# A hybrid attention block on eight cores: shared key-value weights loaded and multiplied while the tokens still arrive

## The chip, the cores and the metric

One Trainium2 chip, all eight of its cores, one program. The metric is the device time of one execution in microseconds, taken on the slowest core. Core c computes the 128 output rows of token block c; it gets all 1024 tokens, rolled so that its own block is always block 7.

## The reference

One layer of a hybrid block, cut to what the change touches and feeds:

```python
h = rmsnorm(x, norm_mix_pre)                       # mean of squares over the 1024 features
proj = h @ w_in                                    # (1024 tokens) x (1024 x 3060)
(g_q, g_k, g_v, g_lr, g_r, d_q, d_k, d_v, i_q, i_k, i_w) = split(proj)
g_log = log_sigmoid(g_lr @ gla_gate_w2 + gla_gate_b) / 16      # gates of the linear attention
i_q = rope(i_q); i_k = rope(layernorm(i_k))                    # 4 indexer heads of 64
score = sum_h i_w[h] * relu(i_q[h] @ i_k.T)                    # one score per query and key
sel = top_k(score, 256)                                        # the keys that each query sees
dsa = softmax(q @ k[sel].T) @ v[sel]                           # one shared key and value of 128
gla = chunked linear attention with g_log, gated by silu(g_r)
x = x + rmsnorm(concat(gla, dsa) @ w_out)
x = x + rmsnorm(relu(rmsnorm(x) @ w_ff1)**2 @ w_ff2)
```

## The kernel before

The program is written by hand, engine by engine; the order on each engine is the order of the code, and semaphores alone tie the engines together. Every product is made of three matmuls on rounded halves: `high` (ACT, line 801) writes the rounded part of a weight chunk, `low` (DVE or POOL) the remainder, and `three` (lines 368 to 370) multiplies high by high, high by low, low by high. A 128 x 2048 chunk of weights or tokens comes in one DMA of 1 MB on SP's queue, into one of a few raw buffers (`raw` 0 to 2, `raw_x`, `raw_gate`), and `load` waits until the chunk that had the buffer before is used (`free`).

The stage that the change touches is the first one:

- SP loads `w_pre`, the small weights `U0` (gate rank, indexer key, head weights), the four token chunks `XT0` to `XT3` (256 features of all 1024 tokens each), tables, `KD` (the 256 columns of the shared key and value), `IQ` (indexer query), rope tables and `KG` (keys of the linear attention).
- ACT makes `xt_hi` of each token chunk (line 804) and the squares (line 815). DVE makes `xt_lo` (line 1243) and adds the squares up (lines 1257 and 1260) into `squares[0]`.
- PE multiplies each token chunk with `U0` as it comes (`small_projection`, lines 416 to 420), turns the result over (line 431), sums the squares over the partitions (line 465, 8 products), and then multiplies `KD` with token block 7 (`dsa_keys`), makes the gates of three pairs of blocks (`gate_pair`, line 458), `KD` with block 6, `IQ`, `KD` with blocks 5 and 4, the last gate pair, the turn of the indexer query (line 485), block 3, the turn of the indexer keys (line 491), block 2, and the first half of the indexer logits (lines 502 and 503), block 1, the second half, block 0. One `dsa_keys` is 24 matmuls of 256 columns.
- DVE makes `mean_sq` (line 1276), POOL raises it to the power -1/2 (`rstd`, line 1116), and everything that DVE does then in this stage needs `rstd`: the layer norm of the indexer keys (from line 1283), the gates (line 1308, one each of eight blocks), the rotated keys `ik_d` (line 1328). `z_ready` counts the gates that are out of PSUM; `ik_roped` tells that `ik_d` is there.
- PSUM banks tie the orders: gate pairs 0 to 3 are in banks 0 to 3, `KD` blocks 7 to 4 in banks 7 and 6, blocks 3 and 2 in bank 1 (after gates 2 and 3 are read), 1 and 0 in bank 0 (after the turned indexer query is read), the turned indexer keys in banks 4 and 5, the logits in banks 4 to 7.
- ACT takes the rectified logits out (`relu_s`, line 891), DVE adds them into `scores` (lines 1357 and 1362), and then searches the threshold of the 256 best keys bit by bit: 32 dependent steps of `junk` (line 1374), `reject` and `key`. While DVE searches, PE, ACT and POOL do the linear attention. Behind it come the attention over the chosen keys, the output product and the feed-forward network.

Of the kernel before, what the change touches and what calls it, by code (L numbers as in the profile page):

```python
# [64 lines left out]
CHUNKS = ["U0", "XT0", "XT1", "XT2", "XT3", "KD", "IQ", "KG", "XN0", "DQ0", "XN1", "DQ1", "GQ", "XN2", "XN3",  # L65
# [31 lines left out]
RAW_SLOT = {"XT3": RAW_X, "XN3": RAW_GATE}  # L97
for _i, _n in enumerate(n for n in CHUNKS[:FF_FIRST] if n not in ("XT3", "XN3")):
    RAW_SLOT[_n] = _i % RAW_SLOTS
# [17 lines left out]
def block_program(nc, t_in, out):  # L117
    base = ExitStack()
    with base:
# [175 lines left out]
        def _(sp):  # L295
# [13 lines left out]
            for n in CHUNKS[:4]:  # L309
                load(n)  # L310
# [3 lines left out]
            load("KD")  # L314
# [7 lines left out]
            free("XT3")  # L322
# [42 lines left out]
        def _(pe):  # L365
# [40 lines left out]
            def small_projection(j):  # L406

                pe.wait_ge(q["w_hi"], INDEX[f"XT{j}"] + 1)
                for part in range(2):
                    if part:  # L410
                        pe.wait_ge(*low_done(f"XT{j}"))
                    for k in (2 * j, 2 * j + 1):
                        for hh in range(2):
                            cols = slice(hh * HALF, (hh + 1) * HALF)
                            if part:
                                m = pe.matmul(ps[0:U0_N, hh, :], u_hi[:, k, :], xt_lo[:, k, cols], start=False,
                                              stop=(k == KT - 1))
                            else:
                                pe.matmul(ps[0:U0_N, hh, :], u_hi[:, k, :], xt_hi[:, k, cols], start=(k == 0), stop=False)  # L419
                                pe.matmul(ps[0:U0_N, hh, :], u_lo[:, k, :], xt_hi[:, k, cols], start=False, stop=False)  # L420
                return m

            for j in range(4):
                m = small_projection(j)
            m.then_inc(q["u0_ready"], 1)
# [42 lines left out]
            dsa_keys(7)  # L468
# [3 lines left out]
            gate_pair(1)  # L472
            pe.wait_ge(q["mean_ready"], 1)
            gate_pair(2)
            dsa_keys(6)
            full_projection("IQ", 3, q["iq_ready"])
            dsa_keys(5)
            dsa_keys(4)
            pe.wait_ge(q["iq_nat"], 1)
            gate_pair(3)  # L480

# [5 lines left out]
            pe.wait_ge(q["z_ready"], 4)  # L487
            dsa_keys(3)
# [5 lines left out]
            dsa_keys(2)  # L494
# [11 lines left out]
            pe.wait_ge(q["iq_t_lo"], 1)  # L506
# [3 lines left out]
            dsa_keys(1)  # L510
            indexer_logits(1)
            dsa_keys(0)
# [268 lines left out]
        def _(act):  # L781
# [26 lines left out]
            for j in range(4):  # L808
                n = f"XT{j}"
                act.wait_ge(*raw_landed(n))  # L810
                for i in range(2):
                    m = scaled(xt_hi[:, 2 * j + i, :], raw_of(n)[:, i * S:(i + 1) * S], w_pre[:, 2 * j + i:2 * j + i + 1])
                m.then_inc(q["w_hi"], 1)
                for i in range(2):
                    act.activation(squares[2 * j + i], raw_of(n)[:, i * S:(i + 1) * S], ACT.Square).then_inc(q["squared_act"], 1)

            act.wait_ge(q["gate_w_in"], 16)
            act.copy(gate_ws[:], gate_w2[:]).then_inc(q["gate_w_hi"], 1)
            high("KD")
# [14 lines left out]
            dsa_keys(7)  # L834
            dsa_keys(6)
# [39 lines left out]
            dsa_keys(5)  # L875
            dsa_keys(4)
# [350 lines left out]
        def _(dve):  # L1227
# [17 lines left out]

            low("U0")
            for j in range(4):
                n = f"XT{j}"
                dve.wait_ge(q["w_hi"], INDEX[n] + 1)
                for i in range(2):  # L1250
                    k = 2 * j + i
                    m = scaled_low(xt_lo[:, k, :], raw_of(n)[:, i * S:(i + 1) * S], w_pre[:, k:k + 1], xt_hi[:, k, :])
                m.then_inc(q["low_v"], 1)
                if j == 3:
                    low("KD")
                dve.wait_ge(q["squared_act"], 2 * j + 2)
                m = dve.tensor_tensor(squares[2 * j], squares[2 * j], squares[2 * j + 1], ALU.add)
                if j:
                    link(m)
                    m = dve.tensor_tensor(squares[0], squares[0], squares[2 * j], ALU.add)  # L1260
                if j < 3:
                    link(m)
            m.then_inc(q["squared"], 1)
# [6 lines left out]
            for hh in range(2):  # L1270
                dve.wait_ge(q["u0_hi"], hh + 1)
                cols = slice(hh * HALF, (hh + 1) * HALF)
                dve.tensor_tensor(u0_s[lo_rows, cols], ps[lo_rows, hh, :], u0_s[lo_rows, cols].bitcast(F32),
                                  ALU.subtract).then_inc(q["u0_lo"], 1)
            dve.wait_ge(q["sums_used"], 1)
            dve.tensor_scalar(mean_sq[:], ps[:, 2, 0:NB], 1.0 / D, EPS, ALU.mult, ALU.add).then_inc(q["mean_ready"], 1)  # L1276
            low("IQ")
# [65 lines left out]
            dve.tensor_tensor(iq_s[64:P, :], ps[64:P, 0, :], iq_s[64:P, :].bitcast(F32), ALU.subtract).then_inc(q["iq_t_lo"], 1)  # L1343
            for hh in range(2):
                cols = slice(hh * HALF, (hh + 1) * HALF)
                dve.wait_ge(q["ik_t_hi"], hh + 1)
                dve.tensor_tensor(ik_lo[:, cols], ps[:, 4 + hh, :], ik_hi[:, cols].bitcast(F32),
                                  ALU.subtract).then_inc(q["ik_t_lo"], 1)
            log_gates(0)
            low("KG")  # L1350
# [248 lines left out]
```

## Time and profile before

| | |
|---|---|
| median of 3 runs | 302.11 us (301.46 to 302.42) |
| the profiled execution | 300.68 us |
| its span, slowest core (core 1) | 298.9 us |
| spans of the eight cores | 296.4, 298.9, 298.8, 296.7, 296.4, 298.5, 298.8, 295.7 us |
| PE busy | 263.6 us, 88% of the span |
| DVE busy | 229.8 us, 77% |
| ACT busy | 177.1 us, 59% |
| POOL busy | 99.2 us, 33% |
| DMA | 61.54 MB, 206 GB/s on average |

The span runs from the first to the last instruction of a core; the execution's own time is 1.8 us more. PE is TensorE, DVE VectorE, ACT ScalarE, POOL GpSimd, SP the queue that issues the DMAs. Times in the rows below count from the start of the span.

### The profile page before, as it was taken

The numbers are of one execution on the slowest core, as the hardware profiler recorded it, in microseconds if no ns is written. First come the engines' busy times: TensorE is split into PE (matmuls) and PEld (weight loads), VectorE is DVE, ScalarE is ACT, GpSimd is POOL, SyncE is SP. The second block draws the span as 40 slices with busy tenths as digits, with TensorE's granted clock in tenths as the row PEclk, the third lists the DMA queues.
The fourth block names the chain that finished last, engine by engine and source line by source line (L and its number), as shares of the span: only waits on it lengthen the run. The fifth ranks groups of instructions, "written<-read, shape, count | busy, mean of one in ns | idle before, by whom it ended". The sixth has DMA issues, their size and how long they took to land.

```text
span 298.9 us, 3768 instructions; the slowest of 8 cores (295.7 to 298.9 us)
## 1 busy us (share of the span) xinstructions
PE 263.6 (88%) x1452; PEld 224.2 (75%) x1452; DVE 229.8 (77%) x301; ACT 177.1 (59%) x220; POOL 99.2 (33%) x77
## 2 busy tenths in 40 slices
PE   0395799999999899998998999379999999999991
PEld 0263799999999889973686878368888888888870
DVE  0599779478999999999469877585699797796742
ACT  3698506577655342112695982764988878777710
POOL 0000056144969997899045350015000000000001
PEclk9999579999999999999999999859999999999998
DMA  6999950021193246989200538999999999999201
GB/s 141 330 323 265 346 205 1 2 89 55 42 296 138 89 143 190 295 260 272 109 2 0 176 111 264 305 325 313 284 327 322 321 348 344 350 339 352 92 0 71
DMA packets 10218, 61.54 MB, mean 206 GB/s; under 512 B 1636, under 2 KB 2008, under 8 KB 3416
## 3 DMA queue, kind: packets, MB, share of 16 engines
q1 hardware_dynamic: 10200, 61.30, 63.6%
q8 instruction: 11, 0.18, 0.2%
q14 instruction: 7, 0.06, 0.1%
HBM read 60.77 MB, written 0.52 MB: 205 GB/s over the span
## 4 chain that ended last, share of the span: by engine, by line
PE 47%; DVE 33%; ACT 8%; DMA 6%; issue 3%; POOL 1%; SPq 0%; DVEq 0%; POOLq 0%; ACTq 0%
DVE junk L1374 14%; PE ps L368 13%; PE ps L369 12%; PE ps L370 12%; DMA raw<-in_F_1b 3%; DMA raw<-in_XT 3%; DVE xt_lo L1243 2%; PE ps L390 2%; DVE key L1382 2%; ACT ring_hi L801 2%; DVE reject L1375 2%; DVE prob L1416 2%; ACT xt_hi L804 1%; PE ps L713 1%; DVE scores L1362 1%
## 5 line engine op out<-in xcount | busy, mean ns | idle before, releaser
L1239 DVE TENSOR_TENSOR ring_lo<-raw,ring_hi 128x2048 fp32r<-128x2048 f32 (+1 forms) x27 | 60.2, 2245 | 18.6 <-ACT ring_hi L801 18.5
L801 ACT CAST ring_hi<-raw 128x2048 fp32r<-128x2048 f32 (+1 forms) x34 | 63.5, 1883 | 13.6 <-DMA raw<-in_U 4.4
L368 PE MATMUL ps<-ring_hi,xt_hi 128*128 128x256 f32 (+1 forms) x152 | 45.4, 299 | 1.4 <-POOL ring_lo L1095 1.4
L369 PE MATMUL ps<-ring_lo,xt_hi 128*128 128x256 f32 (+1 forms) x152 | 44.8, 295 | 0.0
L370 PE MATMUL ps<-ring_hi,xt_lo 128*128 128x256 f32 (+1 forms) x152 | 44.7, 294 | 0.0
L1374 DVE TENSOR_SCALAR_CACHE_REDUCE junk<-scores,key 128x1024 bf16<-128x1024 f32 x32 | 40.9, 1279 | 1.1
L1215 POOL TENSOR_SCALAR stat<-stat 128x1 f32<-128x1 f32 x3 | 3.3, 1111 | 111.0 <-ACT sq_junk L1078 86.9
L1095 POOL TENSOR_TENSOR ring_lo<-raw,ring_hi 128x2048 fp32r<-128x2048 f32 x7 | 32.7, 4682 | 0.5 <-ACT ring_hi L801 0.5
L1239 DVE TENSOR_TENSOR more_lo<-raw,more_hi 128x2048 fp32r<-128x2048 f32 x12 | 27.2, 2289 | 7.1 <-ACT more_hi L801 7.1
L368 PEld LDWEIGHTS ps<-ring_hi,xt_hi 128*128 128x128 f32 x152 | 30.1, 198 | 2.1 <-POOL ring_lo L1095 1.6
L369 PEld LDWEIGHTS ps<-ring_lo,xt_hi 128*128 128x128 f32 x152 | 30.1, 198 | 0.5
L370 PEld LDWEIGHTS ps<-ring_hi,xt_lo 128*128 128x128 f32 x152 | 30.1, 198 | 0.3
L801 ACT CAST more_hi<-raw 128x2048 fp32r<-128x2048 f32 x12 | 22.7, 1909 | 4.2 <-DMA raw<-in_F_0b 3.4
L419 PE MATMUL ps<-xt_hi,ring_hi 128*116 128x512 f32 x16 | 7.4, 461 | 12.4 <-ACT xt_hi L804 12.4
L368 PE MATMUL ps<-ring_hi,x1t_hi 128*128 128x512 f32 x40 | 16.1, 401 | 0.0
L368 PE MATMUL ps<-ak_hi,ring_hi 128*128 128x256 f32 x56 | 16.0, 285 | 0.0
L369 PE MATMUL ps<-ak_lo,ring_hi 128*128 128x256 f32 x56 | 15.8, 283 | 0.0
L370 PE MATMUL ps<-ak_hi,ring_lo 128*128 128x256 f32 x56 | 15.8, 283 | 0.0
L1116 POOL TENSOR_TENSOR rstd<-mean_sq,half_neg 128x8 f32<-128x8 f32 x1 | 3.7, 3686 | 36.4 <-DVE mean_sq L1276 36.4
L368 PE MATMUL ps<-ring_hi,ht_hi 128*128 128x512 f32 x40 | 15.7, 392 | 0.0
L370 PE MATMUL ps<-ring_hi,x1t_lo 128*128 128x512 f32 x40 | 15.6, 391 | 0.0
L369 PE MATMUL ps<-ring_lo,x1t_hi 128*128 128x512 f32 x40 | 15.6, 390 | 0.0
(268 smaller groups left out, 656.7 us busy)
## 6 DMA issues: line engine op xcount, KB each, us to landing
raw<-in_WO SPq DMA_DIRECT2D x4, 1024.0 KB, 5.9
raw<-in_XT SPq DMA_DIRECT2D x3, 1024.0 KB, 8.3
raw<-in_XN SPq DMA_DIRECT2D x3, 1024.0 KB, 5.9
raw<-in_DQ SPq DMA_DIRECT2D x2, 1024.0 KB, 5.4
w_gr<-in_GR SPq DMA_DIRECT2D x2, 1024.0 KB, 8.3
w_gv<-in_GV SPq DMA_DIRECT2D x2, 1024.0 KB, 8.3
raw<-in_F_0a SPq DMA_DIRECT2D x2, 1024.0 KB, 12.9
raw<-in_F_0b SPq DMA_DIRECT2D x2, 1024.0 KB, 7.9
```

The costliest lines, as they stand in the source:

```text
L368: pe.matmul(out_ap, a_hi, b_hi, start=first, stop=False, skip_group_check=shared)
L369: pe.matmul(out_ap, a_hi, b_lo, start=False, stop=False, skip_group_check=shared)
L370: return pe.matmul(out_ap, a_lo, b_hi, start=False, stop=last, skip_group_check=shared)
L390: m = pe.matmul(ps[:, bank, :], own_t[:, k, :], w[:, i, :], start=(k == 0), stop=(k == KT - 1))
L419: pe.matmul(ps[0:U0_N, hh, :], u_hi[:, k, :], xt_hi[:, k, cols], start=(k == 0), stop=False)
L801: act.copy(split_of(n)[0], raw_of(n)).then_inc(q["w_hi"], 1)
L1095: pool.tensor_tensor(lo, raw_of(n), hi.bitcast(F32), ALU.subtract).then_inc(q["low_g"], 1)
L1239: dve.tensor_tensor(lo, raw_of(n), hi.bitcast(F32), ALU.subtract).then_inc(q["low_v"], 1)
L1243: return dve.scalar_tensor_tensor(out=dst, in0=src, scalar=scale, in1=hi.bitcast(F32), op0=ALU.mult, op1=ALU.subtract)
L1374: link(dve.tensor_scalar(junk[:], scores[:], thr, None, ALU.is_ge, ALU.add, accum_out=count[:]))
L1375: link(dve.tensor_scalar(reject[:], count[:], float(TOPK), bit, ALU.is_lt, ALU.mult))
L1382: lambda: dve.tensor_scalar(key[:], key[:], reject[:], following, ALU.bitwise_xor, ALU.bitwise_xor))
```

## The change

`KD` moves in the list of chunks from behind `XT3` to behind `XT0`, and is loaded, split on ACT and split on DVE at that place; `XT2` now has the buffer `raw_x`, and `XT3` waits for the buffer of `XT0`. A new helper on PE, `late_keys(j)`, multiplies `KD` with blocks 7 to 4 for the two feature tiles of token chunk j alone, 24 matmuls a call, and `kd_ready` is counted in its last call. Its four calls take the places of `dsa_keys` 7 to 4. On DVE the squares of a token chunk are added one chunk later (`add_squares`), the low part of `IQ` comes ahead of `mean_sq`, and the low part of `KG` ahead of `ik_lo`. On PE `dsa_keys` 3 to 0 each move one place forward.

```diff
--- before.py
+++ after.py
...
-CHUNKS = ["U0", "XT0", "XT1", "XT2", "XT3", "KD", "IQ", "KG", "XN0", "DQ0", "XN1", "DQ1", "GQ", "XN2", "XN3",
+CHUNKS = ["U0", "XT0", "KD", "XT1", "XT2", "XT3", "IQ", "KG", "XN0", "DQ0", "XN1", "DQ1", "GQ", "XN2", "XN3",
           "WO0", "WO1", "WO2", "WO3"]
...
 FF_RAW_SLOTS = (3, 0, 1, 4, 2, 5)
-RAW_SLOT = {"XT3": RAW_X, "XN3": RAW_GATE}
-for _i, _n in enumerate(n for n in CHUNKS[:FF_FIRST] if n not in ("XT3", "XN3")):
+RAW_SLOT = {"XT2": RAW_X, "XN3": RAW_GATE}
+for _i, _n in enumerate(n for n in CHUNKS[:FF_FIRST] if n not in ("XT2", "XN3")):
     RAW_SLOT[_n] = _i % RAW_SLOTS
...
             sp.dma_start(w_pre[:], t_in["w_pre"]).then_inc(q["pre_in"], 16)
-            for n in CHUNKS[:4]:
+            for n in ("U0", "XT0", "KD", "XT1", "XT2"):
                 load(n)
...
             load("XT3")
-            load("KD")
             for dst, name, n in ((gate_b, "gate_b", 256), (ik_w, "ik_w", IDX_DIM), (ik_b, "ik_b", IDX_DIM),
...
             load("KG")
-            free("XT3")
+            free("XT2")
             sp.dma_start(cap[:], t_in["cap"]).then_inc(q["cap_in"], 16)
...
-            def small_projection(j):
+            def small_projection(j, between=None):
...
                     if part:
+                        if between is not None:
+                            between()
                         pe.wait_ge(*low_done(f"XT{j}"))
...
-            for j in range(4):
-                m = small_projection(j)
-            m.then_inc(q["u0_ready"], 1)
+            def late_keys(j):
+                if j == 0:
+                    pe.wait_ge(*low_done("KD"))
+                w_hi, w_lo = by_k("KD", KT)
+                for p in range(OWN, 3, -1):
+                    bank, side = KD_PLACE[p]
+                    cols = slice(p * P, (p + 1) * P)
+                    for k in (2 * j, 2 * j + 1):
+                        m = three(ps[:, bank, side * 256:side * 256 + 256], xt_hi[:, k, cols], xt_lo[:, k, cols],
+                                  w_hi[:, k, :], w_lo[:, k, :], k == 0 and side == 0, k == KT - 1 and side == 1, True)
+                    if j == 3:
+                        m.then_inc(q["kd_ready"], 1)
+            small_projection(0)
+            small_projection(1, lambda: late_keys(0))
+            small_projection(2)
+            small_projection(3).then_inc(q["u0_ready"], 1)
+            late_keys(1)
             pe.wait_ge(q["tab_in"], 16)
...
             m.then_inc(q["sums_used"], 1)
-            dsa_keys(7)
+            late_keys(2)
             pe.wait_ge(q["gate_w_split"], 1)
...
             gate_pair(1)
+            late_keys(3)
             pe.wait_ge(q["mean_ready"], 1)
             gate_pair(2)
-            dsa_keys(6)
             full_projection("IQ", 3, q["iq_ready"])
-            dsa_keys(5)
-            dsa_keys(4)
+            pe.wait_ge(q["z_ready"], 4)
+            dsa_keys(3)
             pe.wait_ge(q["iq_nat"], 1)
             gate_pair(3)
+            dsa_keys(2)
...
             m.then_inc(q["iq_t_ready"], 1)
-            pe.wait_ge(q["z_ready"], 4)
-            dsa_keys(3)
             pe.wait_ge(q["ik_roped"], 1)
...
                     m.then_inc(q["ik_t_ready"], 1)
-            dsa_keys(2)
+            pe.wait_ge(q["iq_t_lo"], 1)
+            dsa_keys(1)
...
-            pe.wait_ge(q["iq_t_lo"], 1)
             pe.wait_ge(q["ik_t_lo"], 2)
...
             indexer_logits(0)
-            dsa_keys(1)
+            dsa_keys(0)
             indexer_logits(1)
-            dsa_keys(0)
             pe.wait_ge(q["kd_evac"], 6)
...
                     act.activation(squares[2 * j + i], raw_of(n)[:, i * S:(i + 1) * S], ACT.Square).then_inc(q["squared_act"], 1)
+                if j == 0:
+                    high("KD")
...
             act.copy(gate_ws[:], gate_w2[:]).then_inc(q["gate_w_hi"], 1)
-            high("KD")
             act.wait_ge(q["u0_ready"], 1)
...
-            dsa_keys(7)
-            dsa_keys(6)
+            for p in (7, 6, 5, 4):
+                dsa_keys(p)
             act.wait_ge(q["iq_ready"], 1)
...
             gate_ln(0)
-            dsa_keys(5)
-            dsa_keys(4)
             act.wait_ge(q["iq_t_ready"], 1)
...
+            def add_squares(j):
+                dve.wait_ge(q["squared_act"], 2 * j + 2)
+                m = dve.tensor_tensor(squares[2 * j], squares[2 * j], squares[2 * j + 1], ALU.add)
+                if j:
+                    link(m)
+                    m = dve.tensor_tensor(squares[0], squares[0], squares[2 * j], ALU.add)
+                if j < 3:
+                    link(m)
+                return m
             low("U0")
...
                 m.then_inc(q["low_v"], 1)
-                if j == 3:
+                if j == 0:
                     low("KD")
-                dve.wait_ge(q["squared_act"], 2 * j + 2)
-                m = dve.tensor_tensor(squares[2 * j], squares[2 * j], squares[2 * j + 1], ALU.add)
-                if j:
-                    link(m)
-                    m = dve.tensor_tensor(squares[0], squares[0], squares[2 * j], ALU.add)
-                if j < 3:
-                    link(m)
-            m.then_inc(q["squared"], 1)
+                else:
+                    add_squares(j - 1)
+            add_squares(3).then_inc(q["squared"], 1)
...
                                   ALU.subtract).then_inc(q["u0_lo"], 1)
+            low("IQ")
             dve.wait_ge(q["sums_used"], 1)
             dve.tensor_scalar(mean_sq[:], ps[:, 2, 0:NB], 1.0 / D, EPS, ALU.mult, ALU.add).then_inc(q["mean_ready"], 1)
-            low("IQ")
...
             dve.tensor_tensor(iq_s[64:P, :], ps[64:P, 0, :], iq_s[64:P, :].bitcast(F32), ALU.subtract).then_inc(q["iq_t_lo"], 1)
+            low("KG")
             for hh in range(2):
...
             log_gates(0)
-            low("KG")
...
```

SP's queue, from the load of `U0` on (`raw`, `raw_x` are the buffers, `in_KD` the chunk). Before:

```order
L306 DMA raw<-in_U0 128x928
L306 DMA raw<-in_XT0 128x2048
L306 DMA raw<-in_XT1 128x2048
L306 DMA raw<-in_XT2 128x2048 [waits low_v]
L311 DMA tab<-in_tab 128x777
L312 DMA gate_w2_sb<-in_gate_w2 116x256
L306 DMA raw_x<-in_XT3 128x2048
L306 DMA raw<-in_KD 128x2048 [waits squared_act,low_v]
```

Now:

```order
L306 DMA raw<-in_U0 128x928
L306 DMA raw<-in_XT0 128x2048
L306 DMA raw<-in_KD 128x2048
L306 DMA raw<-in_XT1 128x2048 [waits low_v]
L306 DMA raw_x<-in_XT2 128x2048
L311 DMA tab<-in_tab 128x777
L312 DMA gate_w2_sb<-in_gate_w2 116x256
L306 DMA raw<-in_XT3 128x2048 [waits squared_act,low_v]
```

`KD` stands right behind `XT0`, `XT2` ahead of the tables, and `XT3` where `KD` stood, behind the same wait for the buffer of `XT0`.

PE, the end of the products of `xt_hi` of the second token chunk with `U0` (here `ring_hi` by `xt_hi` in 116 rows); `MATMUL` with 128x256 is a product of `KD`. Before:

```order
L419 MATMUL ps<-xt_hi,ring_hi 116x512
L420 MATMUL ps<-xt_hi,ring_lo 116x512
L416 MATMUL ps<-xt_lo,ring_hi 116x512 [waits low_v]
L416 MATMUL ps<-xt_lo,ring_hi 116x512 x3
L419 MATMUL ps<-xt_hi,ring_hi 116x512 [waits w_hi]
```

Now:

```order
L420 MATMUL ps<-xt_hi,ring_hi 116x512
L421 MATMUL ps<-xt_hi,ring_lo 116x512
L367 MATMUL ps<-ring_hi,xt_hi 128x256 [waits low_v]
L368 MATMUL ps<-ring_lo,xt_hi 128x256
L369 MATMUL ps<-ring_hi,xt_lo 128x256
```

Where the low part of the chunk followed at once, 24 products of `KD` stand between, behind a wait for its low part; three more such groups follow, behind the last `small_projection`, behind the sums of squares and behind the second gate pair.

DVE, from the low part of the last token chunk to the first use of `rstd` (`sq` are squares; `ring_lo<-raw,ring_hi` is `low`, the first one of before that of `KD`, the others that of `IQ`). Before:

```order
L1239 TENSOR_TENSOR ring_lo<-raw,ring_hi 128x2048 [waits w_hi]
L1257 TENSOR_TENSOR sq_c<-sq_c,sq_d 128x1024 [waits squared_act]
L1260 TENSOR_TENSOR sq<-sq,sq_c 128x1024 [waits v_chain]
L1267 SCALAR_TENSOR_TENSOR gate_ws<-gate_ws,tab,gate_w2_sb 116x256 [waits gate_w_hi,tab_in]
L1273 TENSOR_TENSOR u0_s<-ps,u0_s 16x512 [waits u0_hi] x2
L1276 TENSOR_SCALAR mean_sq<-ps 128x8 [waits sums_used]
L1239 TENSOR_TENSOR ring_lo<-raw,ring_hi 128x2048 [waits w_hi]
L1283 TENSOR_TENSOR ik_c<-ps,rstd 128x256 [waits u0_nat_ready,rstd_ready]
```

Now:

```order
L1263 TENSOR_TENSOR sq_b<-sq_b 128x1024 [waits squared_act]
L1266 TENSOR_TENSOR sq<-sq,sq_b 128x1024 [waits v_chain]
L1263 TENSOR_TENSOR sq_c<-sq_c,sq_d 128x1024 [waits squared_act,v_chain]
L1266 TENSOR_TENSOR sq<-sq,sq_c 128x1024 [waits v_chain]
L1287 SCALAR_TENSOR_TENSOR gate_ws<-gate_ws,tab,gate_w2_sb 116x256 [waits gate_w_hi,tab_in]
L1293 TENSOR_TENSOR u0_s<-ps,u0_s 16x512 [waits u0_hi] x2
L1253 TENSOR_TENSOR ring_lo<-raw,ring_hi 128x2048 [waits w_hi]
L1297 TENSOR_SCALAR mean_sq<-ps 128x8 [waits sums_used]
L1303 TENSOR_TENSOR ik_c<-ps,rstd 128x256 [waits u0_nat_ready,rstd_ready]
```

The low part of `KD` is gone from here, two more additions of squares have moved behind the low part of the last token chunk, and the low part of `IQ` stands ahead of `mean_sq`.

## Rows read from the trace of the kernel before

**Rows 1.** Chain in order of time, core 1: start us, us, what.

```profile
26.20 2.49 DVE xt_lo L1243 x2
...
33.44 3.46 PE ps L465 x16
...
57.69 0.87 PE ps L491 x8
...
67.92 0.60 ACT relu_s L891
...
75.16 1.30 DVE junk L1374 x2
```

**Rows 2.** Waits in 75 to 145 us, core 1: who on whom, us in total, times, longest.

```profile
PE ps L390 <- DVE q_lo L1392: 0.8, 1, 0.8
```

**Rows 3.** DMA issues in single windows, core 1: count, KB, us to landing; XT2, XT3, KD, IQ.

```profile
raw<-in_XT SPq DMA_DIRECT2D x1, 1024.0 KB, 7.9
raw_x<-in_XT SPq DMA_DIRECT2D x1, 1024.0 KB, 12.3
raw<-in_KD SPq DMA_DIRECT2D x1, 1024.0 KB, 10.6
raw<-in_IQ SPq DMA_DIRECT2D x1, 1024.0 KB, 12.5
```

**Rows 4.** Timeline of ACT, then of SP, core 1: start us, us, engine, line, [idle before].

```profile
22.33 2.19 ACT L804 ACTIVATE xt_hi<-raw_x,w_pre 128x1024 fp32r<-128x1024 f32 x2 [0.18 <-DMA raw_x<-in_XT]
...
14.84 0.33 SPq L306 DMA_DIRECT2D raw<-in_KD  x1
```

**Rows 5.** Timeline of DVE, core 1.

```profile
32.05 1.23 DVE L1260 TENSOR_TENSOR sq<-sq,sq_c 128x1024 f32<-128x1024 f32 x1
...
33.71 1.31 DVE L1273 TENSOR_TENSOR u_s<-ps,u_s 16x512 fp32r<-16x512 f32 x2
36.94 0.17 DVE L1276 TENSOR_SCALAR mean_sq<-ps 128x8 f32<-128x8 f32 x1 [1.93 <-PE ps L465]
37.14 2.29 DVE L1239 TENSOR_TENSOR ring_lo<-raw,ring_hi 128x2048 fp32r<-128x2048 f32 x1
40.98 0.76 DVE L1283 TENSOR_TENSOR ik_c<-ps,rstd 128x256 f32<-128x256 f32 x2 [1.55 <-POOL rstd L1116]
...
45.67 1.66 DVE L1308 SCALAR_TENSOR_TENSOR gate<-ps,rstd,gate_b_sb 128x256 f32<-128x256 f32 x4
...
50.35 1.98 DVE L1328 TENSOR_TENSOR ik_d<-ik_c,ik_sq 128x512 f32<-128x512 f32 x2
...
55.52 0.69 DVE L1343 TENSOR_TENSOR iq_s<-ps,iq_s 64x512 fp32r<-64x512 f32 x1 [0.24 <-ACT iq_s L878]
58.78 1.29 DVE L1347 TENSOR_TENSOR ik_lo<-ps,ik_hi 128x512 fp32r<-128x512 f32 x2 [2.57 <-ACT ik_hi L881]
```

**Rows 6.** Windows, core 1: PE, PEld, DVE, ACT, POOL busy us, granted clock, DMA share, GB/s.

```profile
26.90:31.70 4.80, 1.22 (x5) 0.70 (x6) 4.80 (x4) 3.35 (x5) 0.00 (x0) 0.94 1.01 368
31.70:41.30 9.60, 9.60 (x45) 9.35 (x46) 6.03 (x8) 2.10 (x2) 3.89 (x2) 0.50 0.79 267
41.30:60.00 18.70, 18.70 (x159) 18.70 (x158) 14.27 (x29) 8.59 (x12) 6.91 (x8) 1.00 0.13 52
```

**Rows 7.** Timeline of POOL, core 1, then core 0: the power that makes rstd.

```profile
37.26 3.69 POOL L1116 TENSOR_TENSOR rstd<-mean_sq,half_neg 128x8 f32<-128x8 f32 x1 [36.37 <-DVE mean_sq L1276]
...
37.05 1.66 POOL L1116 TENSOR_TENSOR rstd<-mean_sq,half_neg 128x8 f32<-128x8 f32 x1 [36.15 <-DVE mean_sq L1276]
```

**Rows 8.** Timeline of PE, core 1: first logits of the first half, first product behind them.

```profile
61.28 0.40 PE L502 MATMUL ps<-ik_hi,iq_s 128*128 128x512 f32 x1
...
63.15 0.28 PE L368 MATMUL ps<-ring_hi,xt_hi 128*128 128x256 f32 x1
```

**Rows 9.** Timeline of ACT, core 2.

```profile
35.68 1.90 ACT L801 CAST ring_hi<-raw 128x2048 fp32r<-128x2048 f32 x1 [2.62 <-DMA raw<-in_IQ]
...
68.05 1.80 ACT L891 ACTIVATE relu_s<-ps 128x512 f32<-128x512 f32 x3
```

## The prediction

> **What bounds the kernel now.** I read the chain that ended last first, in order of time. It starts with the token loads, then follows DVE's low parts (XT3's at 26.20), PE's sums of squares (33.44), PE without a gap to the turn of the indexer keys (57.69), ACT's fifth rectified logit (67.92), and the 32 search steps from 75.16 [rows 1]. So what the change is worth is the shift of 67.92: the way from there to 75.16 (ACT and DVE pass the last four logits to and fro) is the same code. The waits of 75 to 145 us tell whether the end follows the search: PE waits for q_lo, the first thing DVE makes for others behind the search, only 0.8 us [rows 2]. PE's side must therefore move too; it does, since its linear attention begins behind the last KD product and the last rectified logit, and both move forward at least as far.
>
> Three resources meet in the stage. The DMA queue is full: XT3 took 12.3 us from issue to landing, KD 10.6 [rows 3], and ACT waited 0.18 us for XT3 [rows 4]. DVE's chain: squares complete at 33.2, `mean_sq` at 36.94, first use of `rstd` at 40.98, four gates out at 45.67 + 1.58 = 47.25 (z4), `ik_d` complete at 52.2 [rows 5]. PE: 1.22 us busy of the 4.8 before 31.7, then full for 9.6 us at a granted clock of 0.50 (1.2 GHz), 45 matmuls or 0.213 us each, then 159 in 18.7 us at 1.00 (2.4 GHz), 0.118 us each [rows 6].
>
> **The change part by part, on core 1.**
>
> *Loads.* KD now lands where XT1 did, XT1 where XT2 did, about 16.5 (7.9 us behind its issue [rows 3]). XT3 stands where KD stood, behind the same wait (issued at 14.84 [rows 4]) and the same bytes. I take KD's landing: 14.84 + 10.6 = 25.4, 3.1 later than before. Ends: XT3's old landing, 22.3, and IQ's time, 12.5, which gives 27.3 [rows 3]. Before 25.4 nothing is gained, as DVE shows next.
>
> *ACT.* KD's high part (1.9) goes in behind XT0, where ACT would otherwise wait for XT1. XT2's high part ends at 22.8, XT3's at 25.4 + 2.2 = 27.6 [rows 4].
>
> *DVE.* XT2's low part ends at 25.2, two additions of squares (2.45) at 27.7, XT3's low part (2.49) at 30.2, that is 1.5 later than before. Four additions follow instead of KD's low part and two: 4 x 1.23 to 35.1, against 33.2. Gate weights and `u0_s` take 1.75 more (before, from 33.2 to 34.95), to 36.85, the low part of IQ (2.2) to 39.1: `mean_sq` at 39.1, 2.2 later [rows 5]. Its high part is ready: PE's last product with U0 ends at 31.4, ACT's four copies (some 0.5 each) and the cast (1.9 in [rows 9]) end near 35.4.
>
> *PE.* The first 24 KD products fill the wait between XT1 and XT2. Behind U0: 24 x 0.118 to 34.2, the turns to 35.2, sums from 35.2, 16 x 0.118, to 37.1, always if the clock stays at 1.00; that is ahead of 39.1, so the sums cost nothing. Then 24 products, gates, 24 products, gates and IQ to 46.4. Four times 24 products and IQ were 120 matmuls; 48 of them now lie ahead of the sums.
>
> *POOL.* From `mean_sq` to the first use of `rstd` it was 36.94 to 40.98, 4.04 us, with the power at 3.69 us. It started at 37.26, just behind the low part of IQ on DVE (37.14); on core 0, where that low part came later, the same power took 1.66 [rows 5, 7]. Now nothing stands on DVE between the two. I take 1.66: first use at 39.1 + 4.04 - 2.03 = 41.1, 0.1 later than before. Ends: 1.66 and 3.69. The Trainium skill, SBUF — State Buffer, Who interferes with whom, says a DVE instruction with two SBUF inputs and a GpSimd one that reads SBUF exclude each other, the first to issue blocking the other whole. By that rule the power starts at once, as I take it; without it 3.69 would be the operation's own length and everything behind 2.0 later. Core 1's row fits the rule (37.14 + 2.2, then some 1.6 to 40.95).
>
> *From z4.* z4 comes at 47.4; PE, through at 46.4, waits 1.0 us. Then block 3 (2.85), gates (0.25), block 2 (2.85), the query's turn (0.35) to 53.7. `ik_d` (52.3) is there, so the keys' turn (0.87) runs on. ACT's cast (some 0.6) to 54.3, DVE's low part (0.69) to 55.0, then the low part of KG, new here (2.2), and `ik_lo` (1.25) to 58.6 [rows 1, 5]. KD block 1 fits beside it on PE (to 57.9); KG's low part costs 0.7. Logits of the first half take 63.15 - 61.28 = 1.87 [rows 8], to 60.5; block 0 to 63.3; the fifth logit is out 0.64 later and rectified from 64.0, against 67.92. ACT's first four and its logarithm, 3.5 us from 59.3, are done at 62.8. Core 1 gains 3.8 to 3.9.
>
> *Other cores.* On core 2 ACT waited for IQ and cast it from 35.68 [rows 9]. IQ's issue and the bytes ahead of it stay. So the low part of IQ ends at 37.6 + 2.2, `mean_sq` at 39.9, `rstd` is used at 41.9, z4 is 48.2, and with core 1's 16.6 us from there the fifth logit is at 64.8 against 68.05 [rows 9]: 3.2 gained. Cores 0, 4 and 6 are like it, and 1, 3, 5 and 7 like core 1.
>
> **Sum.** Slowest before: core 1 298.9, core 2 298.8. Now 298.9 - 3.8 = 295.1 and 298.8 - 3.2 = 295.6; the slowest falls by 3.3. The profiled execution took 300.68, span 298.9 and 1.8 around it, so 297.4; it lies 1.4 under the median 302.11. On the median: 302.11 - 3.3 = **298.8 us**, 1.1%. A measurement of this kernel can tell about 0.3%, 0.9 us, from no change.
>
> **The rivals.**
>
> *PE's clock falls all the same.* Before, it fell behind the thin stretch (1.22 us of 4.8) [rows 6]. If it is at 1.2 GHz from 31.7 to 41.3 again: 24 products to 36.5, turns to 38.3, sums 3.46 [rows 1] to 41.8; `rstd` used at 43.9, z4 at 50.2. PE, at full clock again, is through IQ at 51.0, which now decides: 51.0 + 16.6 = 67.6, a gain of 0.3 at most, 301.9 us. For it: there are still waits at 27.3 and 29.5. Against: between 27 and 31.4 PE now has some 3 us of work instead of 1.2, and the 4 us before are nearly full.
>
> *XT3 lands late, and the kernel is slower.* Every product with U0, the squares and the mean wait for XT3. Each us behind 25.4 costs a whole us on core 1 from the start; the gain of 3.8 is used up when it lands at 29.2. IQ, some places further back, took 12.5 us on core 1, and on core 2 ACT still waited for it at 35.68 [rows 3, 9]. If XT3 takes 16 us, 30.8, the mean is 5.3 later: 1.5 slower, 303.6 us. Against: KD at just that place took 10.6.
>
> *The power stays long.* 3.69 us again costs 2.0: gain 1.1 to 1.8, about 300.9 us. For it: two rows are few. Against: nothing on DVE could run beside it now.
>
> *Hidden behind the linear attention.* If some transfer or POOL work of 75 to 138 us does not move, only the 0.8 us of [rows 2] are left: 301.3 us. Against: all of it is released by the logits and KD products that move.
>
> **How the numbers follow.** Forecast 0.66; clock falls 0.15; XT3 late 0.07; power long 0.06; hidden 0.04; the last 0.02 I can't name and give to faster and slower alike. The first and the fourth are faster by over 0.3%: 0.73 with its part. Clock and hidden lie within 0.3%: 0.19. Slower: 0.08. The range reaches down to 297.4, where the slow cores gain 4.7, and up to 301.9 for the clock, the power and the hidden case; it leaves out the late XT3 and the tails.
>
> **What would show it.** Right: granted clock 1.00 from 31 to 41 us; XT3 cast near 25.4; the rstd power at 1.7 us; `mean_sq` near 39 to 40 yet the first use of `rstd` near 41 to 42; PE waiting about 1 us for z4; the fifth rectified logit near 64 to 65; the first search step near 71.3 on core 1. Wrong: a clock of 0.5 there, XT3 behind 27, a power over 3 us, or a search that starts 3 us earlier with an end that does not.

## The result, and the profile after

Before 302.26 us, after 299.16 us (medians of the runs beside each other); the ratio is 0.9896, 95% interval 0.9853 to 0.9938. A later measurement of the same kernel gave 0.9921 (0.9904 to 0.9937). So the change is worth 2.4 to 3.1 us; forecast were 3.3, that is 298.8 us. Of the cases named, the one forecast came nearest, though some of its steps missed. Ratios and means leave out executions and cores in which one half of the chip ran at a lower clock than the other, so that two experiments below have no ratio and one has six cores.

The profiled execution took 298.86 us. Spans by core fell from 297.5 to 295.0 on the mean of the eight, the slowest from 298.9 to 296.9: 2.0 us, where the prediction has 3.3 for just these two. Windows of after, core 1 and then core 2 (columns as in [rows 6]):

```profile
26.90:31.70 4.80, 3.85 (x16) 2.41 (x15) 4.50 (x4) 3.60 (x5) 0.00 (x0) 1.00 0.64 196
31.70:41.30 9.60, 9.54 (x68) 9.22 (x67) 8.17 (x9) 3.95 (x5) 0.39 (x1) 0.82 0.97 353
41.30:60.00 18.70, 17.87 (x147) 17.43 (x147) 16.96 (x28) 11.26 (x16) 8.02 (x10) 1.00 0.17 68
...
26.90:31.70 4.80, 3.24 (x13) 1.88 (x11) 3.58 (x4) 4.38 (x5) 0.00 (x0) 1.00 0.55 164
31.70:41.30 9.60, 9.24 (x73) 8.82 (x74) 8.65 (x9) 3.96 (x5) 0.00 (x0) 1.00 0.98 354
41.30:60.00 18.70, 16.20 (x134) 15.76 (x133) 16.42 (x29) 10.16 (x15) 8.37 (x10) 1.00 0.20 76
```

On core 1 PE is busy 3.85 us before 31.7 instead of 1.22, and then does 68 matmuls where it did 45 [rows 6], most of the stretch at 2.4 GHz. The sixth column is the granted clock: 0.82 is a mean of 1.00 and a last part at 0.50.

The chain that ended last, core 1, in the form of [rows 1]:

```profile
18.49 17.82 DMA raw<-in_IQ
36.34 1.91 ACT ring_hi L816
38.31 2.29 issue
40.60 0.18 DVE mean_sq L1297
40.91 1.67 POOL rstd L1130
42.60 0.76 DVE ik_c L1303 x2
...
56.40 0.69 DVE iq_s L1363
57.13 2.29 DVE ring_lo L1253
59.45 1.30 DVE ik_lo L1368 x2
60.80 0.50 PE ps L519
...
66.30 0.61 ACT relu_s L905
...
73.52 1.30 DVE junk L1394 x2
```

PE no longer bounds the stretch; a transfer does. IQ is issued at 18.49 and needs 17.8 us, where it needed 12.5 [rows 3]; ACT casts it at 36.34 after a wait of 2.11, DVE makes its low part ("issue" is the profile's word for it here), and only then the mean, at 40.60 instead of 36.94 [rows 5]. Behind the mean the chain is DVE's nearly throughout. The search starts at 73.4 instead of 75.1; the prediction has 71.3.

Timeline of ACT of after, core 1, against [rows 4]; XT3's cast, then IQ's:

```profile
26.12 2.19 ACT L819 ACTIVATE xt_hi<-raw,w_pre 128x1024 fp32r<-128x1024 f32 x2 [1.09 <-DMA raw<-in_XT]
...
36.34 1.90 ACT L816 CAST ring_hi<-raw 128x2048 fp32r<-128x2048 f32 x1 [2.11 <-DMA raw<-in_IQ]
```

Timeline of DVE of after, core 1, against [rows 5]: last addition of squares, low part of IQ, mean, gates 0 to 3, gates 4 to 7, `iq_s`.

```profile
34.59 1.22 DVE L1266 TENSOR_TENSOR sq<-sq,sq_c 128x1024 f32<-128x1024 f32 x1
...
38.27 2.29 DVE L1253 TENSOR_TENSOR ring_lo<-raw,ring_hi 128x2048 fp32r<-128x2048 f32 x1 [0.72 <-ACT ring_hi L816]
40.60 0.17 DVE L1297 TENSOR_SCALAR mean_sq<-ps 128x8 f32<-128x8 f32 x1
...
47.30 1.66 DVE L1328 SCALAR_TENSOR_TENSOR gate<-ps,rstd,gate_b_sb 128x256 f32<-128x256 f32 x4
...
54.72 1.65 DVE L1328 SCALAR_TENSOR_TENSOR gate<-ps,rstd,gate_b_sb 128x256 f32<-128x256 f32 x4
56.40 0.69 DVE L1363 TENSOR_TENSOR iq_s<-ps,iq_s 64x512 fp32r<-64x512 f32 x1
```

Timeline of POOL of after, core 1, against [rows 7]:

```profile
40.91 1.66 POOL L1130 TENSOR_TENSOR rstd<-mean_sq,half_neg 128x8 f32<-128x8 f32 x1 [40.02 <-DVE mean_sq L1297]
```

The power takes 1.66 us, here and on all eight cores. z4 is out at 48.96, and `iq_s` now stands directly behind the four later gates, with no wait.

Since loads land at other times in each execution, I read every kernel in two numbers, each a mean over the eight profiled cores: the time at which the squares are complete (the end of the last `sq<-sq` addition), and from there to the start of the search (the MEMSET of `key`).

| kernel | squares | to the search | search | ratio (95%) |
|---|---|---|---|---|
| before | 33.4 | 41.9 | 75.2 | 1 |
| after | 35.9 | 37.2 | 73.0 | 0.9896 (0.9853 to 0.9938) |
| e9, after again (six cores) | 36.0 | 37.1 | 73.1 | 0.9921 (0.9904 to 0.9937) |
| e2, first products behind U0 | 35.1 | 38.3 | 73.3 | 0.9984 (0.9948 to 1.0020) |
| e11, second products behind the sums | 35.1 | 41.1 | 76.2 | 1.0051 (1.0034 to 1.0068) |
| e3, before with low IQ ahead | 33.3 | 41.4 | 74.7 | 0.9997 (0.9969 to 1.0025) |
| e1, low IQ behind the mean | 35.0 | 36.8 | 71.7 | 0.9922 (0.9890 to 0.9955) |
| e4, low KG back | 35.6 | 36.6 | 72.2 | 0.9901 (0.9862 to 0.9941) |
| e10, e1 and e4 | 35.4 | 36.2 | 71.7 | none |
| e5, tables behind XT3 | 35.0 | 37.4 | 72.4 | 0.9918 (0.9890 to 0.9946) |
| e6, small loads behind IQ | 35.2 | 37.0 | 72.2 | 0.9882 (0.9860 to 0.9904) |
| e8, all four | 34.8 | 36.3 | 71.0 | 0.9865 (0.9846 to 0.9885) |
| e13, e8 again | 34.9 | 36.2 | 71.1 | none |
| e12, e8 and logits together | 35.0 | 36.0 | 71.0 | 0.9835 (0.9809 to 0.9861) |

The change makes the squares 2.5 us later and what follows 4.7 us shorter: 2.2 us earlier search. In most rows the time follows the search at about 1 us for 1 us. e1 to e4 ran on one chip, where most cores were granted about 0.8 to 0.9 of the clock in the last stages (before: 314.86 us there); there e1 and e2 gave less time than their search says. Their ratios compare among themselves, less well with the others.

### The profile page after: what moved, and what is told of

It reads as the page before. It is cut to its first block, busy times and chain, and to the rows that moved or that the text cites. A ratio compares the mean times of both kernels' runs of the same rounds, so it can differ in the third digit from the quotient of the medians.

```text
span 296.9 us, 3769 instructions; the slowest of 8 cores (292.6 to 296.9 us)
## 1 busy us (share of the span) xinstructions
PE 259.8 (87%) x1452; PEld 219.3 (74%) x1452; DVE 231.4 (78%) x301; ACT 177.2 (60%) x220; POOL 94.8 (32%) x77
## 4 chain that ended last, share of the span: by engine, by line
PE 38%; DVE 36%; DMA 12%; ACT 6%; issue 3%; SPq 2%; POOL 1%; DVEq 0%; POOLq 0%; ACTq 0%
DVE junk L1394 14%; PE ps L367 10%; PE ps L369 10%; PE ps L368 10%; DMA raw<-in_IQ 6%; DMA raw<-in_F_1b 3%; DMA raw<-in_XT 3%; ACT ring_hi L816 3%; PE ps L389 2%; DVE key L1402 2%; DVE reject L1395 2%; DVE ring_lo L1253 2%; DVE prob L1436 2%; PE ps L728 1%; PE ps L628 1%
## 5 line engine op out<-in xcount | busy, mean ns | idle before, releaser
L367 PE MATMUL ps<-ring_hi,xt_hi 128*128 128x256 f32 (+1 forms) x152 | 44.4, 292 | 3.9 <-DVE gate L1328 1.8
L368 PE MATMUL ps<-ring_lo,xt_hi 128*128 128x256 f32 (+1 forms) x152 | 43.8, 288 | 0.0
L369 PE MATMUL ps<-ring_hi,xt_lo 128*128 128x256 f32 (+1 forms) x152 | 43.8, 288 | 0.0
L367 PEld LDWEIGHTS ps<-ring_hi,xt_hi 128*128 128x128 f32 x152 | 29.1, 191 | 5.1 <-DVE gate L1328 2.0
L368 PEld LDWEIGHTS ps<-ring_lo,xt_hi 128*128 128x128 f32 x152 | 29.1, 191 | 0.5
L369 PEld LDWEIGHTS ps<-ring_hi,xt_lo 128*128 128x128 f32 x152 | 29.1, 191 | 0.3
L420 PEld LDWEIGHTS ps<-xt_hi,ring_hi 128*116 128x116 f32 x16 | 3.3, 208 | 17.3 <-issue 12.9
```

What stands on the lines that cost most here:

```text
L367: pe.matmul(out_ap, a_hi, b_hi, start=first, stop=False, skip_group_check=shared)
L368: pe.matmul(out_ap, a_hi, b_lo, start=False, stop=False, skip_group_check=shared)
L369: return pe.matmul(out_ap, a_lo, b_hi, start=False, stop=last, skip_group_check=shared)
```

## The experiments

**Where the products must stand.** The prediction's first reason is that products in the wait for XT2 keep the clock. e2 and e11 take it apart: each moves one quarter of the four blocks' key products, 24 matmuls.

e2:
```diff
-            small_projection(1, lambda: late_keys(0))
+            small_projection(1)
             small_projection(2)
             small_projection(3).then_inc(q["u0_ready"], 1)
+            late_keys(0)
             late_keys(1)
```


> The changed kernel with the first token blocks' products not between the halves of the first latent product but all behind it. Theory (what the change gains is TensorE's granted clock, kept by work that fills the wait for XT2 and XT3): between 27 and 32 us TensorE is thin again as in the kernel before (1.2 of 4.8 us), the granted clock goes to 0.50 somewhere between 31 and 41 us, the sums of squares take 3.5 instead of 1.95 us and the gain shrinks to 0 to 1 us: ratio to the kernel before 0.996 to 1.000. Rival (the clock stays at 1.00 because the work behind U0 suffices; only the place of the 2.8 us of products changes): ratio 0.988 to 0.992, sums of squares still 1.95 us.

e11:
```diff
             small_projection(3).then_inc(q["u0_ready"], 1)
-            late_keys(1)
...
             m.then_inc(q["sums_used"], 1)
+            late_keys(1)
             late_keys(2)
```


> The changed kernel with the second quarter of the four blocks' key products behind the sums of squares instead of ahead of them; the first quarter stays between the halves of XT1's latent product. With the run that moved the first quarter behind XT3's product (clock 1.00 on all cores but one between 31 and 41 us) it halves the prediction's reason. Theory A (the prediction: the fill of the wait for XT2 and XT3 keeps the clock): the granted clock is 1.00 between 31 and 41 us on most cores, sums 1.95 us, search steps from 72 to 73 us. Theory B (it is the fill between the latent products' end and the sums, some 2.8 us in which TensorE of the kernel before had 0 to 0.9 of 1 us busy, that keeps it): the clock falls to 0.50 from about 32 us on most cores, sums 2.5 to 3.5 us, search steps from 74.5 us or later, ratio 0.996 to 1.000.

Windows of core 3 in three stretches (columns as in [rows 6]). The kernel before:

```profile
26.00:32.00 6.00, 2.37 (x13) 1.53 (x12) 5.97 (x5) 4.20 (x6) 0.00 (x0) 0.97 0.96 354
32.00:35.00 3.00, 2.68 (x14) 2.32 (x12) 2.45 (x4) 1.44 (x1) 0.00 (x0) 0.50 0.97 319
35.00:38.00 3.00, 3.00 (x15) 3.00 (x16) 1.56 (x2) 0.00 (x0) 1.27 (x1) 0.50 1.02 354
```

The changed kernel:

```profile
26.00:32.00 6.00, 4.47 (x20) 2.94 (x19) 5.04 (x6) 4.34 (x6) 0.00 (x0) 1.00 1.04 372
32.00:35.00 3.00, 3.00 (x28) 3.00 (x27) 2.93 (x3) 3.00 (x5) 0.00 (x0) 1.00 0.98 343
35.00:38.00 3.00, 2.94 (x26) 2.72 (x25) 2.94 (x5) 0.79 (x1) 0.00 (x0) 1.00 0.98 325
```

e2:

```profile
26.00:32.00 6.00, 4.38 (x23) 3.30 (x23) 5.90 (x6) 3.75 (x6) 0.00 (x0) 1.00 1.04 398
32.00:35.00 3.00, 3.00 (x27) 3.00 (x27) 2.93 (x4) 2.92 (x4) 0.00 (x0) 1.00 0.97 333
35.00:38.00 3.00, 3.00 (x29) 3.00 (x29) 2.94 (x4) 0.00 (x0) 0.00 (x0) 1.00 0.97 330
```

e11:

```profile
26.00:32.00 6.00, 5.30 (x22) 3.48 (x21) 5.62 (x5) 4.33 (x7) 0.00 (x0) 1.00 1.00 363
32.00:35.00 3.00, 0.99 (x8) 0.80 (x8) 2.93 (x4) 3.00 (x4) 0.00 (x0) 0.97 1.00 343
35.00:38.00 3.00, 2.98 (x14) 2.98 (x15) 2.94 (x4) 0.18 (x1) 0.00 (x0) 0.50 0.94 350
```

In e11 PE has nothing but the eight turns between U0's products and the sums, 0.99 of 3 us, and from 35 it is at 1.2 GHz: 14 matmuls in 3 us for after's 26. Six of its cores are at 0.50 throughout 36 to 40 us or nearly so, the other two, 1 and 6, only from 37 or 38 on, behind the sums. In e2 the clock stays at 1.00 from 32 to 44 us on all cores but core 0, which was idle in 26 to 28 (0.10 of 2 us busy) and fell to 0.50 in 30 to 32; core 1, with 0.20 of 2 us, kept 1.00. On core 3 the clock fell behind a thin stretch in both cases: up to 32 us in the kernel before (2.37 of 6 us busy), from 32 to 35 in e11 (0.99 of 3). My expectation of e2 was wrong in that: its stretch up to 32 is not thin (4.38 of 6), as XT3's products and the moved ones reach into it. Its ratio fell into the range that I gave for a lost clock, but not for that reason. In e11 the clock and the search are as theory B has them, the ratio lies above its 0.996 to 1.000.

e11 is near the prediction's case in which the clock falls, and dearer than the gain of 0.3 us priced there: 0.5% slower than before, since the squares come 1.7 us later and the way from them is only 0.8 us shorter. But it changes two things, the clock and the place of 24 products, 2.85 us at full clock, which now stand behind the sums. Its cores tell some of it apart. On cores 1 and 6, whose sums still ran at 2.4 GHz (1.95 us), the way from the squares to the search is 39.9 us, on the other six 41.3 to 41.5, in the changed kernel 36.9 to 37.8. The earlier fall of the clock is thus worth some 1.5 us; the other 2.8 are the place of the products together with the half clock behind the sums, and no run separates these two.

e2 keeps the clock and still loses 1.1 us between the squares and the search. Its sums now stand in PE's queue behind 48 products. The expectation's rival had the clock right and this wait wrong:

```profile
36.62 0.96 PE L449 MATMUL ps<-tab,u_t 116*128 116x116 f32 x8
37.41 1.74 PE L483 MATMUL ps<-tab,sq 128*128 128x1 f32 x15
```

These are PE's rows of e2, core 3, where the squares were complete at 34.7. On the mean of the cores the sums start at 37.9, in the changed kernel at 36.0. Why e2's ratio is near 1, when its search is only 0.3 us behind the changed kernel's, stays open; beside e1 and e4 on its own chip it is 1.6 and 1.2 us behind at the search and 1.9 and 2.6 us in time, which fits e1 and leaves 1.4 us over for e4.

**The low part of IQ.** e3 does that part alone on the kernel before; e1 takes it out of the changed kernel.

```diff
+            low("IQ")
             dve.wait_ge(q["sums_used"], 1)
             dve.tensor_scalar(mean_sq[:], ps[:, 2, 0:NB], 1.0 / D, EPS, ALU.mult, ALU.add).then_inc(q["mean_ready"], 1)
-            low("IQ")
```


> The kernel before with only the low part of IQ ahead of the mean. Theory (by the kernel before's trace the sums at half clock and TensorE's queue bound the stretch up to the keys' turn): the power takes 1.66 us on all cores, the mean stands up to 2 us later, the fifth relu moves by less than 0.5 us: ratio 0.997 to 1.003. Rival (the power of 3.69 us was on the path): the gates and the scores stand 1 to 2 us earlier, ratio 0.993 to 0.997. Second rival (on cores with a late IQ the mean waits): ratio 1.003 to 1.007.

Measured: no change (0.9997), as the first theory has it. The power is 1.66 us on all eight cores (before: 3.69 on five, 1.66 on three), and on the cores where IQ came late the mean moved back, to 40.98 on core 1.

e1 is the same diff with signs changed, on the changed kernel:

> The changed kernel with the low part of IQ behind the mean again. Theory (IQ's late landing holds the mean on some cores: in the changed kernel's trace core 2 had the sums of squares at 36.85 and the mean only at 41.73, behind an IQ cast that waited 2.20 us for its DMA): on cores 1, 2 and 7 the mean stands about 2 us earlier, but the power runs in the shadow of VectorE's low part again, 3.7 instead of 1.66 us, so that the scaled key stands where it stood or up to 1 us earlier. The slowest core gains 0 to 1 us: ratio to the kernel before 0.986 to 0.990, like the changed kernel. Rival (the move ahead of the mean is itself worth 2 us on every core): ratio 0.994 to 0.997.

Measured: ratio 0.9922, above the 0.986 to 0.990 of the theory, like the changed kernel's, and below the rival's 0.994 to 0.997, which its interval (0.9890 to 0.9955) does not exclude. The trace decides: the way from the squares to the search is 0.4 us shorter than the changed kernel's, not 2 us longer. POOL of e1, core 3, whose low part of IQ ran on DVE from 36.76 for 2.29 us:

```profile
36.88 3.69 POOL L1130 TENSOR_TENSOR rstd<-mean_sq,half_neg 128x8 f32<-128x8 f32 x1 [35.99 <-DVE mean_sq L1296]
```

36.76 + 2.29 = 39.05, and 1.5 us later the power is done. Four of e1's cores show 3.68 or 3.69; the other four, which waited for IQ, 1.66. The Trainium skill, SBUF — State Buffer, Who interferes with whom, has a GpSimd operation that reads SBUF and a DVE instruction with two SBUF inputs exclude each other; these rows agree, as the power ends 1.5 us behind the DVE instruction and takes 1.66 alone. So the move does shorten the power by 2.0 us, and pays more for it: in the changed kernel the mean stands 4.1 to 4.9 us behind the squares on all cores, in e1 2.0 us. This part of the change is no gain in itself.

**The low part of KG.** e4 puts it back behind the log gates:

```diff
-            low("KG")
             for hh in range(2):
...
             log_gates(0)
+            low("KG")
```


> The changed kernel with the low part of KG behind the log gates again instead of between iq_s and ik_lo. Theory (it stands on VectorE's path between iq_s at 57.62 and ik_lo at 60.67, and takes 0.7 us there): ik_lo, the first logits and the fifth relu 0.5 to 0.8 us earlier, the time 0.3 to 0.8 us shorter than the changed kernel's: ratio to the kernel before 0.987 to 0.989. Rival (TensorE's keys need KG's low part early, or the relus are bound elsewhere): no difference from the changed kernel, or up to 0.5 us longer.

Measured: from z4 to the first relu 12.0 us on seven cores, where the changed kernel has 12.7 to 12.8: 0.7 to 0.8 us, as expected. The instruction takes 2.29 us, not 0.7; the rest is hidden, since `ik_lo` also waits for PE. The ratio, 0.9901, lies above the 0.987 to 0.989 expected and can't be told from the changed kernel's. e10 takes both low parts back:

> The changed kernel with the low part of IQ behind the mean and the low part of KG behind the log gates again: of the change, only TensorE's part is left. Theory (the two parts were worth 2.5 and 3.1 us apart, search steps starting at 71.7 and 72.2 us on the mean of the cores; they touch different waits): search steps from 71.0 on the mean of the cores, ratio 0.986 to 0.990, 0.3 to 1 us under the control. Rival (both took away the same slack, and the end is bound elsewhere): ratio equal to the control's within 0.3%.

To the search 36.2 us: 0.9 less than the 37.1 of the changed kernel run again beside it (e9), and e1 and e4 alone were 0.4 and 0.5 less. They add up, so they are different waits. Two executions count, 297.69 and 298.44, against 301.25 to 302.33 of before. For e9:

> The changed kernel itself, unaltered, as the control for the runs beside it. On the chip of the first four runs the kernel before took 314.86 us, with the granted clock of the late stages near 0.85 where the first chip had 1.00. Theory (the gain is made before 75 us and is passed on on either chip): ratio to the kernel before 0.988 to 0.992. Rival (where the clock of the late stages is lower the end is bound by TensorE and takes only part of it): ratio 0.993 to 0.997.

It came out at the theory's upper edge, 0.9921. It ran on the chip of e10, whose trace shows a granted clock of 1.00 in the last stages (220 to 290 us), so it says nothing of the chip with the lower one, and the rival there stays untested.

**The loads.** e5 and e6 change only SP's order.

```diff
-            sp.dma_start(tab[:], t_in["tab"]).then_inc(q["tab_in"], 16)
-            sp.dma_start(gate_w2[:], t_in["gate_w2"]).then_inc(q["gate_w_in"], 16)
             load("XT3")
+            sp.dma_start(tab[:], t_in["tab"]).then_inc(q["tab_in"], 16)
+            sp.dma_start(gate_w2[:], t_in["gate_w2"]).then_inc(q["gate_w_in"], 16)
```


> The changed kernel with only the loads of the tables and gate_w2 behind XT3 in SP's queue. Theory (XT3's landing moves the squares, the sums and the mean): the last squares end at 34.9 to 35.4 us on all cores instead of 34.6 to 36.8, IQ stays late on about every third core, search steps from 72.4 to 72.9 on the mean of the cores (73.0 in the changed kernel), ratio 0.989 to 0.992. Rival (the 16 DMA engines are full, the tables' delay comes back as a later gate_ws or turn): unchanged from the changed kernel's 0.992, or above it.

e6 moves `load("IQ")` in the same way, ahead of the loop over gate_b, ik_w, ik_b and gla_w and of w_fpre:

> The changed kernel with only the four broadcast loads and w_fpre behind IQ in SP's queue. Theory (IQ is held by the broadcasts' many small packets and by their issue on SP): no core waits for IQ's DMA before its cast, the mean of squares is only bound by the sums, 4.0 us behind the end of the squares on every core; the slowest core, where IQ's wait cost 1 us, gains about that: ratio 0.988 to 0.991. Rival (IQ is held by the transfers ahead of it, not by the small ones): IQ's waits of 1.4 to 2.2 us stay, ratio 0.992.

DMA issues, core 1, XT3 and IQ (columns as in [rows 3]). The changed kernel:

```profile
raw<-in_XT SPq DMA_DIRECT2D x1, 1024.0 KB, 11.3
raw<-in_IQ SPq DMA_DIRECT2D x1, 1024.0 KB, 17.8
```

e5:

```profile
raw<-in_XT SPq DMA_DIRECT2D x1, 1024.0 KB, 8.6
raw<-in_IQ SPq DMA_DIRECT2D x1, 1024.0 KB, 15.8
```

e6:

```profile
raw<-in_XT SPq DMA_DIRECT2D x1, 1024.0 KB, 11.1
raw<-in_IQ SPq DMA_DIRECT2D x1, 1024.0 KB, 11.1
```

In e5 XT3's cast starts without a wait on every core, at 23.6 to 25.0 (changed kernel: 24.7 to 27.2), and the squares are 0.9 earlier; three cores still wait 2.3 to 2.6 us for IQ, and the ratio, 0.9918, is that of the changed kernel's second measurement. Both theory and rival allow it; the search, 72.4, is where the theory has it. In e6 no core waits for IQ, the mean stands 4.1 us behind the squares on all of them, and the ratio is 0.9882, as the theory has it. Its interval (0.9860 to 0.9904) touches the changed kernel's, so that the wait is gone is shown, what it is worth in time is not clear of the noise.

e8 has all four edits, e13 is e8 once more, and e12 exchanges two lines of it:

> As the kernel with both low parts back, and on SP's queue the loads of the tables and gate_w2 behind XT3, and the four broadcast loads and w_fpre behind IQ. Theory (XT3's and IQ's transfers are held by their place in SP's queue: XT3 was issued at 15.29 and landed at 27.1, IQ was issued at 19.09 and took 18.4 us): XT3's cast starts 0.5 to 1.6 us earlier, IQ's cast 1 to 2 us earlier on the cores where it waits, ratio 0.983 to 0.988. Rival (the 16 DMA engines are full in this stretch at 300 to 350 GB/s, and an order of small loads doesn't move the large ones; the tables come late instead): same as the kernel with both low parts back, or up to 1 us longer.

> The kernel with both low parts back and both groups of loads moved, unaltered, as control and second measurement. Theory: ratio 0.985 to 0.989 as before (0.9865), search steps from 71.0 on the mean of the cores, no wait for IQ's DMA on any core. Rival (the first ratio was a chance of few runs): 0.989 to 0.992, like the changed kernel.

```diff
-            dsa_keys(0)
             indexer_logits(1)
+            dsa_keys(0)
```


> As the kernel with both low parts back and both groups of loads moved, and the second four logits directly behind the first four, ahead of block 0's key product. Theory (the fifth relu stood 4.67 us behind the first because TensorE does block 0's 24 products of 2.9 us between the logits; VectorE's scores need 3.6 us for the first four, so about 1.0 us of it is on the path): fifth relu about 3.5 us behind the first, search steps 0.6 to 1.0 us earlier than the kernel without this edit (70.0 to 70.4 instead of 71.0), ratio 0.983 to 0.986. Rival (TensorE then waits for the relus before each logit, and its own queue, which holds block 0's keys, becomes later by as much, so that the end does not move): search earlier, time the same within 0.3%.

e8: 0.9865, searches of its eight cores between 70.7 and 71.4 (changed kernel: 71.7 to 74.6), no wait for IQ. Against the 0.9921 of the changed kernel beside it that is another 1.7 us, and the intervals lie apart. The one execution of e13 that counts took 296.65 us, its profile repeats e8's. In e12 the step from the first to the fifth relu is 4.45 us instead of 4.67, so my 1.0 us was too much; DVE of e12, core 2:

```profile
56.40 1.22 DVE L1358 SCALAR_TENSOR_TENSOR gate<-gate,decay 128x1024 f32<-128x1024 f32 x1
57.53 2.29 DVE L1253 TENSOR_TENSOR ring_lo<-raw,ring_hi 128x2048 fp32r<-128x2048 f32 x1
59.74 0.96 DVE L1377 TENSOR_SCALAR scores<-relu_s,iw 128x512 f32<-128x512 f32 x1
```

The first relu is there at 59.5, but the low part of KG, put back by another of the edits, holds the first score until 59.74, and ACT's third relu waits for it until 60.79. The ratio, 0.9835, is the best of all, but its interval overlaps e8's and its search is no earlier (71.0), so a gain of this edit is not shown. Either is faster than before and than the changed kernel's 0.9921.

## Why the prediction came out, and where it didn't

*What bounds it.* Right in the main: the end moved with the search, and PE's wait for q_lo behind it stayed 0.8 us on core 1, as in [rows 2].

*Clock.* Right for the sums, too simple in its reason, and not on all cores. PE does the sums at 2.4 GHz (1.95 us on seven cores, 1.85 on one, for up to 3.58), but cores 0 and 1 are at 0.50 in 38 to 40 us, behind the sums, and core 4 in 30 to 32. That cost little: PE had about 1 us to wait for z4 on four of the other cores, as predicted, and on cores 0 and 1 it waits 0 and 0.26 us instead, while their ways from the squares to the search, 37.1 and 37.6 us, are like the others'. The 24 products in the wait for XT2 were named as what keeps the clock; e11 has them there and loses it, e2 has both groups behind U0 and keeps it on seven cores. So the sums' clock hangs on the products behind U0. The first 24 need their place so that the sums do not queue behind them.

*Power.* Right: 1.66 us and 2.0 from mean to first use of `rstd`, on all cores.

*Loads.* This is the step that failed: "IQ's issue and the bytes ahead of it stay", and IQ's high part "is ready" on core 1. IQ took 17.8 us there, and its late landing delayed ACT on cores 1, 2 and 7, where the prediction has 0, 2, 4 and 6. XT3 was cast at 26.12 instead of 25.4. Core 1's mean came at 40.6, 1.5 late: 0.7 through the squares, 0.8 through IQ. Core 2's came at 41.7 instead of 39.9. e5 and e6 show that both landings hung on the order of SP's queue, XT3's on the tables ahead of it, IQ's on the small loads.

*From z4.* Mis-sized: 17.3 us to the fifth relu on core 1, 17.4 on core 2, predicted 16.6. DVE's part of `iq_s` was predicted 6.9 behind z4 and stands 7.4 behind it. On core 1 the two things ahead of it end together: ACT's cast, which waited for PE's turn of the query, at 55.74 + 0.59 = 56.33, and the four later gates on DVE, which I had not put ahead of it, at 56.37. So PE's and ACT's steps alone make the 0.5, and the gates hide behind them; the rest is 0.1 in the low part of KG and 0.1 to 0.2 between the logits and the relu. The fifth relu came at 66.3 and 67.5 instead of 64.0 and 64.8.

So the search gained 1.6 us on core 1 and 0.6 on core 2, where 3.8 and 3.2 were forecast, and 2.2 on the mean. That the median came within 0.4 us of the forecast all the same is in part luck: other cores gained more (cores 0 and 6 3.3 and 4.1), and spans fell more than the search, 2.6 us on the mean, 2.4 and 1.9 on cores 1 and 2. What of the latter is the clock of later stages and what chance I did not separate. The profiled execution took 298.86 us where 297.4 was forecast, and the later measurement gives 2.4 us for the forecast 3.3.

## What to carry to other kernels

Where work fills a wait of TensorE to keep its clock, look at the whole stretch up to the next full one: with half of the filling behind the sums this kernel was 0.5% slower than before, with all of it ahead 0.8 to 1.0% faster. Where an operation is moved ahead of a wait on the critical path, ask when its own input lands on the latest core, not on the one whose trace was read; on core 1 late loads took back 1.5 of the 3.8 us forecast. And put small loads that are used late behind the large one that is used first: it cost nothing, took away the wait for IQ on all cores, and the ratio was 0.1 to 0.4% lower, which is at the edge of the noise.

## What the runs showed of the hardware that was not expected

The same 1 MB load, IQ, with the same issue order, landed after 12.5 to 17.8 us on the eight cores of the kernel before, and after 13.0 to 18.4 us on those of the changed kernel. With four broadcasts and one small table (260 KB) issued behind it, it took 9.6 to 11.1 us on all eight: 2.5 to 8.4 us less than the same core of the changed kernel, where the bytes alone explain some 0.8 us at 330 GB/s, a rate near those in the windows above. Why the small loads cost so much, and why not equally on all cores, no run shows.

The granted clock falls to 0.50 for two to four microseconds in 36 to 42 us on two cores of the changed kernel and on five of e8's, behind 4 us or more in which PE was busy all but 0.1 us, the last 1.95 us with the 16 one-column matmuls of the sums. Other cores with the same rows keep 1.00. No run here shows what makes the difference.
